# Sliding attention: steps ordered by query tile over both heads, and the result of a finished pair read between the two query tiles of the pair two ahead

## The edit

On each engine the four tiles of a pair are gone through with the query tile as the outer loop and the head as the inner one: transposes, exponentials, copies of the transposed weights, maxima and weights. The scores on TensorE were in this order already. Besides, ScalarE's read of the finished product of pair t moves from behind all four exponentials of pair t+2 to between those of query tile 0 and those of query tile 1, and VectorE's write of HLO of pair t moves in the same way from behind the four weights of pair t+2 to between the two query tiles. The instructions are the same in number, shape and kind. The order of the claims of PSUM banks by stage is unchanged; within a pair, the claims for the transposes now go by query tile as well.

```diff
--- before.py
+++ after.py
@@ -1123,8 +1123,8 @@
                                start=True, stop=True).then_inc(*mark("filled", ("ws", 2 * t + i, qt)))
 
                 def transposes(t):
-                    for h in (2 * t, 2 * t + 1):
-                        for qt in range(2):
+                    for qt in range(2):
+                        for h in (2 * t, 2 * t + 1):
                             pe.wait_ge(*done("swa_p", (h, qt)))
                             pe.wait_ge(*bank_free(("wt", h, qt)))
                             bank = bank_of(("wt", h, qt))
@@ -1524,9 +1524,9 @@
                         for kt in range(4):
                             A(b3["VS"][:, kt, :], bank_of(("sv", kt))[:, 0:256], ACT.Copy).then_inc(*freed(("sv", kt), "swa_v", kt))
                     split_ahead("qkv", j)
-                def exps(t):
-                    for h in (2 * t, 2 * t + 1):
-                        for qt in range(2):
+                def exps(t, parts=(0, 1)):
+                    for qt in parts:
+                        for h in (2 * t, 2 * t + 1):
                             i = swa_at(h, qt)
                             act.wait_ge(*done("swa_nm", (h, qt)))
                             act.wait_ge(*done("filled", ("ws", h, qt)))
@@ -1547,10 +1547,12 @@
                             A(b3["PTX"][:, q:q + 4, qt * P:qt * P + P],
                                         bank.rearrange("p (k q) -> p k q", k=4), ACT.Copy).then_inc(*freed(key, "swa_pt", (h, qt)))
                     if t + 2 < 8:
-                        exps(t + 2)
+                        exps(t + 2, (0,))
                     act.wait_ge(*done("filled", ("wo2", t)))
                     bank = bank_of(("wo2", t))
                     A(HHI[:, t, 0:SEQ], bank[:, 0:SEQ], ACT.Copy).then_inc(*mark("swa_ohi", t))
+                    if t + 2 < 8:
+                        exps(t + 2, (1,))
 
             def norm_hi(tag, n, l=None, n3=None):
 
@@ -2235,9 +2237,9 @@
                             ln(v.tensor_reduce(nm, bank, AX_X, ALU.max, negate=True))
                             TS(nm, nm, SWA_SCALE, b3["NS"][:, 0, h:h + 1], ALU.mult, ALU.min).then_inc(*mark("swa_nm", (h, qt)))
 
-                def weights(t):
-                    for h in (2 * t, 2 * t + 1):
-                        for qt in range(2):
+                def weights(t, parts=(0, 1)):
+                    for qt in parts:
+                        for h in (2 * t, 2 * t + 1):
                             i = swa_at(h, qt)
                             rs = b3["RS"][:, 0, i:i + 1]
                             v.wait_ge(*done("swa_es", (h, qt)))
@@ -2252,8 +2254,10 @@
                 for t in range(8):
                     if t + 2 < 8:
                         maxima(t + 2)
-                        weights(t + 2)
+                        weights(t + 2, (0,))
                     attended(("wo2", t), HLO[:, t, 0:SEQ], HHI[:, t, 0:SEQ], "swa_ohi", "swa_o", t)
+                    if t + 2 < 8:
+                        weights(t + 2, (1,))
                 residual("swao", ("b2", 1), 5, SEQ, 1)
 
             v.wait_ge(*done("const_loaded", 0))
```

## What the kernel has to compute

```python
def swa_mixer(hx, hc, w_qkv, sink, w_o, cos, sin, ctx_out):   # Hk=4, G=4, Dh=64, window 128
    ...
    def block(args):                                          # n: the query tile, 128 rows
        n, q_rot, q_pl = args
        ...
        s_w = jnp.einsum('bkgqd,bkjd->bkgqj', q_rot, k_b).astype(jnp.float32) * scale
        s_w = jnp.where(valid, s_w, NEG_INF)
        s_c = ctx_scores(q_pl)
        s_s = jnp.broadcast_to(sink_b, s_c.shape[:-1] + (1,))
        p_w, p_c, _ = joint_softmax(s_w, s_c, s_s)
        return pv('bkgqj,bkjd->bkgqd', p_w, v_b) + pv('bkgqc,bkcd->bkgqd', p_c, v_c)
    ...
    out_x = o.transpose(0, 3, 1, 2, 4).reshape(B, L, Hk * G * Dh) @ w_o
```

## Where the time went without the edit

| | |
|---|---|
| time, median of 3 runs | 2730.14 us (2729.25 to 2732.17) |
| the profiled execution's own time | 2733.89 us |
| its span | 2732.1 us |
| mean granted clock of TensorE in it | 0.987 |
| PE busy | 2644.0 us (97%) |
| DVE busy | 1647.7 us (60%) |
| ACT busy | 1156.2 us (42%) |
| exponentials of this attention (L1534), first and last start | 2430.1 and 2486.7 us |

### One profiled run, no edit

The page is one execution under the profiler, slowest core; times in us unless marked ns, Lnnn a source line. Parts: engine busy times, 40 slices in busy tenths (PEclk is TensorE's granted clock), DMA queues, the critical chain, the costliest instruction groups (busy, mean ns, idle before and its releaser), DMA issues.

```text
span 2732.1 us, 39831 instructions
## 1 busy us (share of the span) xinstructions
PE 2644.0 (97%) x16362; PEld 2330.5 (85%) x16362; DVE 1647.7 (60%) x2718; ACT 1156.2 (42%) x1804; POOL 0.3 (0%) x5
## 2 busy tenths in 40 slices
PE   7999999999999999999999999999999999988998
PEld 6999999999999998888874788888888888876998
DVE  6655777766577775556640546556665444576554
ACT  6465545546454453222252543222243232456443
POOL 0000000000000000000000000000000000000000
PEclk9999999999999999999999999999999999999999
DMA  5543577644456764445522114445534445341554
GB/s 179 179 146 109 172 237 225 198 137 144 132 183 206 225 188 139 145 149 159 168 69 77 39 47 140 149 143 162 160 118 139 147 147 169 114 144 59 173 181 129
DMA packets 116531, 404.70 MB, mean 148 GB/s; under 512 B 13056, under 2 KB 18176, under 8 KB 116224
## 3 DMA queue, kind: packets, MB, share of 16 engines
q1 hardware_dynamic: 116352, 402.17, 46.6%
HBM read 399.10 MB, written 1.05 MB: 146 GB/s over the span
## 4 chain that ended last, share of the span: by engine, by line
PE 87%; DVE 6%; ACT 4%; issue 1%; DMA 1%; SPq 1%; DVEq 0%; ACTq 0%
PE psum L592 25%; PE psum L594 25%; PE psum L593 25%; PE psum L967 3%; PE psum L994 2%; DVE wlo L1641 1%; ACT whi L1197 1%; ACT L1267 1%; PE psum L1059 1%; PE psum L1033 1%; ACT HHI L1217 1%; PE psum L1015 1%; PE psum L1005 1%; DVE arena L1695 0%; DVE arena L2235 0%
## 5 line engine op out<-in xcount | busy, mean ns | idle before, releaser
L592 PE MATMUL psum<-HHI,whi 128*128 128x256 f32 (+1 forms) x3488 | 1121.8, 322 | 34.7 <-DVE wlo L1641 13.4
L593 PE MATMUL psum<-HLO,whi 128*128 128x256 f32 (+1 forms) x3488 | 1109.1, 318 | 0.0
L594 PE MATMUL psum<-HHI,wlo 128*128 128x256 f32 (+1 forms) x3488 | 1108.7, 318 | 0.0
L1641 DVE TENSOR_TENSOR wlo<-wring,whi 128x1024 fp32r<-128x1024 f32 x589 | 706.5, 1223 | 338.2 <-ACT whi L1197 335.9
L1197 ACT ACTIVATE whi<-wring 128x1024 fp32r<-128x1024 f32 x589 | 604.7, 1053 | 390.9 <-PE psum L594 359.5
L592 PEld LDWEIGHTS psum<-HHI,whi 128*128 128x128 f32 x3488 | 672.7, 193 | 91.2 <-DVE wlo L1641 17.3
L593 PEld LDWEIGHTS psum<-HLO,whi 128*128 128x128 f32 x3488 | 672.9, 193 | 43.9 <-issue 1.4
L594 PEld LDWEIGHTS psum<-HHI,wlo 128*128 128x128 f32 x3488 | 672.4, 193 | 41.8
L592 PE MATMUL psum<-HIDHI,whi 128*128 128x256 f32 (+1 forms) x1122 | 368.9, 329 | 0.0
L593 PE MATMUL psum<-HIDLO,whi 128*128 128x256 f32 (+1 forms) x1122 | 368.1, 328 | 0.0
L594 PE MATMUL psum<-HIDHI,wlo 128*128 128x256 f32 (+1 forms) x1122 | 368.1, 328 | 0.0
(11 more groups left out here) (297 smaller groups left out, 1939.3 us busy)
## 6 DMA issues: line engine op xcount, KB each, us to landing
wring<-ffn_in SPq DMA_DIRECT2D x264, 512.0 KB, 4.1
wring<-mod_w SPq DMA_DIRECT2D x144, 512.0 KB, 4.2
wring<-ffn_out SPq DMA_DIRECT2D x96, 448.0 KB, 4.0
wring<-w_proj SPq DMA_DIRECT2D x66, 512.0 KB, 4.0
wring<-w_gate SPq DMA_DIRECT2D x64, 512.0 KB, 4.1
wring<-ffn_out SPq DMA_DIRECT2D x48, 512.0 KB, 4.2
wring<-w_up SPq DMA_DIRECT2D x20, 512.0 KB, 3.3
wring<-w_out SPq DMA_DIRECT2D x16, 512.0 KB, 3.6
```

Source lines behind the costliest of these rows:

```text
L592: mm(out_, w[0], a[0], start=start, stop=False)
L593: mm(out_, w[0], a[1], start=False, stop=False)
L594: return mm(out_, w[1], a[0], start=False, stop=stop)
L1641: TTN(wlo[:, i, :], wring[:, raw_slot(tag, k), :], whi[:, i, :].bitcast(F32), ALU.subtract).then_inc(sem("weights_lo"), 1)
```

## Measured

Change in run time: -0.22%.

The changed kernel takes 2724.15 us (median of 15 runs, 2718.89 to 2727.08) against 2730.4 us for the kernel before (median of 15 runs, 2724.84 to 2733.85). The ratio is 0.9978 with a 95% interval from 0.9971 to 0.9986: some 6 us (4 to 8 us) faster. The profiled execution took 2722.55 us. First the page of the changed kernel, then its waits from 2424 to 2488 us (total us, times, longest us); the lines after the diff are numbered two higher on VectorE, so L2237 is the maximum (before L2235), L2249 the weights (L2247) and L2212 the write of HLO (L2210).

A forecast was written before the change was run, and what follows sets the result against it. The prediction took a ring of TensorE and VectorE, 8.00 us a round, to bound the loop; 4.4 us (rounds) + 0.8 (start) - 0.1 (end) = 5.1 us gained, giving 2725.0 us, range 2723.3 to 2728.0.

The forecast's parts named there:

- The main cause: In the attention loop, TensorE and VectorE wait on each other in a ring, 8.00 us a round; neither wait should remain.
- the term of the rounds: Over the five loop rounds in which TensorE waited, 4.4 us gained; VectorE's six waits of 6.0 us bound it from above.
- the term of the start: At the loop's start, first scores of pair 2 wait 2.1 us for an exponential now done earlier; some 0.8 us gained.
- the term of the end: At the loop's end, the 2.25 us before the second last product stay; the sum takes off 0.1 us.
- the new round: In the loop, the round falls to what TensorE itself needs, 8.00 - 0.89 = 7.11 us.
- The engine that takes over: In the new loop round TensorE sets the pace at 7.11 us, hardly above VectorE's 6.97 us.
- the predicted loss there: At the loop's end, up to 0.3 us may be lost, as exponentials of query tile 1 wait for pair 5's product.
- faster by over 0.2%: Outcome branch for the whole kernel: a time below 2724.7 us, chance 0.44; within 0.2% had 0.51, slower 0.05.

## Afterwards

### Why the prediction was right, and which of its terms were not

The prediction was 2725.0 us, 5.1 us less than 2730.1 us, from three terms: 4.4 us from TensorE's waits in five rounds, 0.8 us at the loop's start, less 0.1 us at its end. Measured were 2724.15 us and a ratio of 0.9978 (0.9971 to 0.9986), some 6 us. The main cause was named rightly and the sum came out near. But the term of the rounds was too small and named the wrong engine as the next limit, the term of the start was right only at an equal clock, and the term of the end missed 1.6 us.

**The main cause: a ring of TensorE and VectorE, one round of 8.00 us per pair, now 6.87 us.** Before, TensorE could begin the scores of query tile 1 only when VectorE had written HLO of an older pair, since they take the PSUM bank of its product; VectorE, going by head, then did one maximum and stood until those scores were there. The wait was on both sides, 0.89 us of TensorE and 1.03 us of VectorE in each round. In the changed kernel both are gone, TensorE is busy for 27.40 of 27.40 us of the four rounds, and those rounds take 27.48 us where they took 32.00: 4.5 us of the 6.6 us by which the stretch from the loop's first maximum to the output projection shrank in the two profiled executions. Behind that stretch all executions agree within 0.4 us, so the gain reaches the end in full, as predicted.

**Either side breaks the ring, and the halves do not add up.** The prediction counted both halves toward one gain and was silent on how it splits. With the order by query tile alone the round is 7.15 us and the ratio 0.9979 (0.9970 to 0.9989); with the earlier reads alone 6.87 us and 0.9978 (0.9968 to 0.9989); with both 6.87 us and 0.9978. The order gives VectorE other work while it waits for the scores but leaves them late; the earlier reads alone free the bank 0.64 us before TensorE wants it, and that leaves no wait in the steady rounds. That a wait of TensorE is worth its price in a round was put to the test too: with the changed orders and one added wait of 1.12 us the round was 8.23 us, and VectorE stood 1.03 us in it again.

The Trainium skill, Perfetto Trace Analysis, section "Optimization Strategy", says that the same gap repeating on the engine that should be saturated can mean too little SBUF or PSUM for the next tile. The gap here was of that kind, 0.89 us in five rounds ahead of matmuls that wanted a bank, and the trace agrees that a bank was what they lacked. The cure did not need more banks: with the same eight of them the gap vanished when the bank's last reader was issued two weights earlier. That such a place in the order counts follows from what the same skill says in PSUM — Partial Sum Buffer, section "Engine vs sequencer instructions": the queues of ScalarE and VectorE are strictly first in, first out. The trace agrees: VectorE stood 1.03 us (2459.02 to 2460.05) before a maximum of query tile 1, while the next maximum in its program, of query tile 0 of the second head, had had its scores since 2457.43.

**The term that was too small: the new round, 7.11 us predicted, 6.84 us for TensorE.** The prediction took TensorE's idle time, 0.89 us, from the round of 8.00 us. But the wait cost more than the idle time that the profile shows. These rows are of the kernel before:

```profile
2455.73 0.70 PE L1115 MATMUL psum<-arena 64*128 64x256 f32 x4
...
2456.73 0.70 PE L1122 MATMUL psum<-arena 64*128 64x256 f32 x4
...
2459.95 1.95 PE L1145 MATMUL psum<-arena 128*64 128x256 f32 x16
```

The scores of query tile 1 started 2.59 us after those of query tile 0 before the change (2455.73 to 2458.32) and start 1.54 us after them now: 1.05 us for a wait shown as 0.89. The other 0.16 us is overlap that was lost: the last matmuls of query tile 0 are shown busy for 0.70 us, yet in the changed kernel the next ones start 0.54 us behind their start (2458.39 to 2458.93). The product followed the scores of query tile 1 after 1.63 us before and 1.53 us now, 0.10 us more. Together that is 1.15 us, and 8.00 - 1.15 = 6.85. The added wait shows the same from the other side: 1.12 us of idle time made the round 1.39 us longer.

**The engine that takes over was named wrongly.** The prediction had TensorE set the new round, 7.11 us against 6.97 us for VectorE. Measured are 6.84 us for TensorE and 6.87 us for VectorE, which waits for nothing and whose work is the chain that ended last from pair 3 to pair 7. Its own round was mis-sized in the same way: in the kernel before, a maximum followed the one before it after 1.96 us (2458.09 to 2460.05), and without a wait after 0.85 us, so the wait shown as 1.03 us cost 1.11 us.

The step from the last rounds to the product of pair 6 fell from 7.96 to 7.37 us; with the order by query tile alone, where the product is read behind all exponentials, it was 6.89 us. So the predicted loss there, up to 0.3 us for exponentials that wait for the product, is borne out in kind and was more like 0.5 us, but it came off a larger gain.

**The start: 0.8 us predicted; it came at an equal clock, and the clock took it away.** The first scores of pair 2 begin 0.86 us sooner (9.28 us after the first maximum in place of 10.14). By the first maximum of pair 3 nothing is left of it in the two profiled executions: 21.16 us against 21.00. The failed step is the clock, of which the prediction took no account. TensorE's first transposes and scores run at 1.2 GHz in part, and in the kernel before (first two rows) the clock rose ahead of the product of pair 0. In the changed one (last two rows) it fell behind the first scores of pair 2 and rose only at the end of that product:

```profile
2439.23 1.23 PE L1115 MATMUL psum<-arena 64*128 64x256 f32 x4 [2.14 <-ACT arena L1534]
...
2443.96 1.95 PE L1145 MATMUL psum<-arena 128*64 128x256 f32 x16
```

```profile
2433.57 0.70 PE L1115 MATMUL psum<-arena 64*128 64x256 f32 x4 [1.59 <-ACT arena L1534]
...
2438.20 3.68 PE L1145 MATMUL psum<-arena 128*64 128x256 f32 x16
```

That is not the kernel's doing as far as two executions of each can show: in its second one the kernel before took 3.46 us for this product. From 9 us behind the first maximum to the first maximum of pair 3 the mean clock was 0.80 in the kernel before and 0.72 in the changed one. Where it was nearly the same, the gain is there: 21.93 us before (0.74) against 21.16 us changed (0.72), 0.77 us; and 21.00 us before (0.80) against 19.94 us (0.82) with the changed orders and a wait added in later rounds, 1.06 us. A second execution of the changed kernel, at 0.61, took 22.56 us. So the clock moves this edge by more than the term is worth.

**The end: a loss of 0.1 us predicted, 1.6 us won.** Between the products of pairs 6 and 7 the kernel before takes 6.42 us (6.36 in its second execution) and the changed one 4.79 us (4.78). The prediction held that the 2.25 us of idle time ahead of product 6 would stay, and they did (2.32 us after). What differs is the granted clock in the 4 us behind that idle time: 0.58 and 0.64 in the kernel before, 1.00 in the changed one. The five executions with at least one half of the change all have the short end, the three with neither have the long one. Idle time of TensorE in the rounds is not the reason: with it filled in the kernel before the end was 6.29 us, with it put back into the changed kernel it was 4.78 us. Nor is the length of the loop, as that last kernel had the longest rounds of all (32.90 us for four). The reason stays open; the 1.6 us is measured, but not explained.

So luck has a part in how near the sum came. In the two profiled executions the four rounds and the step behind them gave 5.1 us (4.52 + 0.59) where the prediction had 4.3 us with its loss of 0.1 us; the end gave 1.6 us that it did not count, and the start lost 0.16 us in place of winning 0.8 us. Together 6.6 us against 5.1 us. The size of the gain put it just into the branch "faster by over 0.2%", to which the prediction gave 0.44.

### What to carry to other kernels

When two engines each show a wait of about a microsecond per round and each wait ends with the other's work, look for a ring, and break it where it is cheapest: issue the last reader of the contended buffer earlier, or give the waiting engine an independent tile to work on. Here one of the two brought most of it: the stretch of 69.25 us fell to 63.40 us with the second cure alone, and with both to 62.67 us at the same mean clock at the loop's start; there VectorE's own work sets the round. Size the gain by the distance between the starts of back-to-back instructions with and without the wait, and not by the idle time alone: here 1.15 us for 0.89 us shown. And before an edge of a loop is compared between two executions, compare their granted clocks over it.

### What the runs showed of the hardware

The granted clock of TensorE does not follow from the length of the last idle time: behind 2.25 us it fell to 0.58 on average over 4 us in the kernel before, behind 2.32 us in the changed kernel and 2.38 us with the reads moved alone it stayed at 1.00. At the loop's start the same program left 1.2 GHz at different places in different executions, about 14 and 18 us behind the loop's first maximum in the kernel before and about 17.5 and 19.5 us in the changed one, and the first maximum of pair 3 came between 21.0 and 21.9 us after the first one in the kernel before and between 21.2 and 22.6 us in the changed one. In seven executions that part was the longer, the lower the mean clock over it; the one exception among neighbours is the old order at 0.74 (21.93 us) beside the new orders at 0.72 (21.16 and 21.29 us). Matmuls that follow one another start up to 0.16 us before the ones ahead of them are shown to end, and a wait between them costs that too.
